# First layer: three of four gate tiles as seven block products beside delta rule and attention, with VectorE's sums placed anew

**Profiler page.** How to read it: one execution, slowest core, us unless ns; L and a number is a source line. 1 busy time by engine, 2 the same in 40 slices (tenths; PEclk the granted TensorE clock), 3 DMA queues, 4 the chain that set the end, 5 groups by cost and what they waited for, 6 DMA issues and landing times.

```text
span 1968.8 us, 27431 instructions
## 1 busy us (share of the span) xinstructions
PE 1662.1 (84%) x12096; PEld 1078.5 (55%) x12096; DVE 613.2 (31%) x1033; ACT 307.8 (16%) x609; POOL 25.9 (1%) x22
## 2 busy tenths in 40 slices
PE   7999999999999999999999966676766666566667
PEld 4988966898799548899885422222222222222222
DVE  2866631465555553366763100000000000000001
ACT  2141413342211122321421000000000000000001
POOL 2000001000000000000100000000000000000000
PEclk9999999999999999999999988887778787878889
DMA  8632280444295225403569999999999999999998
GB/s 313 250 139 87 86 299 15 158 174 159 85 336 171 74 101 203 136 2 83 185 235 380 429 436 426 436 428 435 429 435 429 433 433 429 434 429 435 427 436 336
DMA packets 109574, 558.61 MB, mean 284 GB/s; under 512 B 14312, under 2 KB 49197, under 8 KB 95789
## 3 DMA queue, kind: packets, MB, share of 16 engines
q1 hardware_dynamic: 108857, 556.09, 70.2%
q10 hardware_dynamic: 628, 1.20, 0.2%
HBM read 556.22 MB, written 1.05 MB: 283 GB/s over the span
## 4 chain that ended last, share of the span: by engine, by line
PE 62%; DMA 35%; ACT 1%; DVE 1%; issue 1%; DVEq 0%; SPq 0%; ACTq 0%
DMA ring<-in_w_exp_up 17%; DMA ring<-in_w_exp_down 16%; PE ps L992 9%; PE ps L393 9%; PE ps L2603 7%; PE ps L4398 6%; PE ps L565 4%; PE ps L4350 4%; PE ps L606 4%; PE ps L2849 3%; PE ps L878 2%; PE ps L3428 1%; PE ps L707 1%; DMA ring<-in_w_ada 1%; PE ps L989 1%
## 5 line engine op out<-in xcount | busy, mean ns | idle before, releaser
L4398 PE MATMUL ps<-ring,xn 128*32 128x512 f32 x1984 | 306.4, 772 | 169.3 <-DMA ring<-in_w_exp_up 114.6
L4398 PEld LDWEIGHTS ps<-ring,xn 128*32 128x32 f32 x1984 | 71.0, 136 | 362.6 <-issue 181.7
L4350 PE MATMUL ps<-ring,hT 128*32 128x512 f32 x960 | 146.2, 762 | 104.2 <-DMA ring<-in_w_exp_down 103.8
L4519 DVE TENSOR_TENSOR hT<-hT,ps 128x512 f32<-128x512 f32 x16 | 11.0, 688 | 563.8 <-PE ps L4398 563.8
L393 PE MATMUL ps<-hT,ring 128*128 128x256 f32 x752 | 163.9, 379 | 0.8 <-issue 0.8
L393 PEld LDWEIGHTS ps<-hT,ring 128*128 128x128 f32 x752 | 142.5, 190 | 21.6 <-issue 2.3
L4350 PEld LDWEIGHTS ps<-ring,hT 128*32 128x32 f32 x960 | 34.2, 135 | 205.3 <-DMA ring<-in_w_exp_down 119.1
L4211 PEld LDWEIGHTS ps<-xn,xs 128*128 128x128 f32 x512 | 62.3, 192 | 55.7 <-issue 55.1
L4523 DVE COPY xn<-ps 128x512 f32<-128x512 f32 x16 | 11.1, 691 | 239.9 <-PE ps L4350 239.9
L992 PE MATMUL ps<-hT,ring 128*128 128x128 f32 x672 | 83.2, 278 | 1.2 <-ACT tok L1082 0.8
L992 PEld LDWEIGHTS ps<-hT,ring 128*128 128x128 f32 x672 | 78.3, 192 | 5.1 <-issue 4.9
(11 more groups left out here) (644 smaller groups left out, 2075.8 us busy)
## 6 DMA issues: line engine op xcount, KB each, us to landing
ring<-in_w_exp_gate SPq DMA_DIRECT2D x28, 4096.0 KB, 23.5
ring<-in_w_exp_up SPq DMA_DIRECT2D x28, 4096.0 KB, 25.3
ring<-in_w_exp_down SPq DMA_DIRECT2D x27, 4096.0 KB, 23.4
ring<-in_w_in SPq DMA_DIRECT2D x27, 2048.0 KB, 8.0
ring<-in_w_ffn_in SPq DMA_DIRECT2D x11, 2048.0 KB, 9.1
ring<-in_w_exp_gate SPq DMA_DIRECT2D x7, 2048.0 KB, 10.4
ring<-in_w_ffn_out SPq DMA_DIRECT2D x5, 2048.0 KB, 14.5
ring<-in_w_exp_up SPq DMA_DIRECT2D x5, 2048.0 KB, 12.6
```

The costliest lines, as they stand in the source:

```text
L4350: last = nc.tensor.matmul(k.ps[32 * i:32 * i + 32, Y + h, :], act_t[:, i, j, :], down_row(e, 2 * GATES + j, i, opening)[:, h * BANK:(h + 1 ...
L4398: last = nc.tensor.matmul(hidden_block(j, bank), xe[:, 2 * n + cc, :], hidden_columns(slot(e, q, EFF, opening)[:, cc, :], j), start=n == 0 ...
```

**Starting point.**

| | before |
|---|---|
| median of 3 runs | 1970.09 us (1969.4 to 1974.19) |
| profiled execution | 1970.56 us, span 1968.8 us |
| TensorE busy over the span | 84% |
| VectorE, ScalarE busy | 31%, 16% |
| mean granted TensorE clock, whole span | 0.922 |
| stage of delta rule and attention | about 156 to 247 us |
| in 156 to 190 us: TensorE, VectorE, ScalarE busy | 33.71, 22.05, 2.77 us; granted clock 1.00 |
| in 215 to 237 us: the same | 22.00, 15.32, 7.74 us; granted clock 1.00 |

**Task.**

```python
qkv_dn, z_dn, beta_logit, a_logit, qkv_mb, z_mb, merge_logit = jnp.split(h @ w_in, cuts, axis=-1)
...
o_dn = gated_delta_rule_chunked(l2_normalize(q_dn), l2_normalize(k_dn), v_dn, g, beta)
y_dn = (rms_norm(o_dn, dn_norm_g) * jax.nn.silu(z_dn)) @ w_proj_dn
o_mb = moba_attention(q_mb, k_mb, v_mb)
y_mb = (o_mb * jax.nn.silu(z_mb)) @ w_proj_mb
gate_dn, gate_mb = jnp.split(jax.nn.sigmoid(merge_logit), N_BRANCH, axis=-1)
mixed = (gate_dn * y_dn + gate_mb * y_mb) @ w_out
return x + gate[:, None, :] * rms_norm(mixed, g_post)
```

**Change tried.** The second gate tile goes from `GateFill` to `SevenFill`, which now has three tiles and starts at PSUM bank 2. Its weights are loaded where those of the second plain tile were, in the stage before. VectorE's sums of block tile 0 are placed around the delta rule's chunk products: t1 and t2 right behind the inversion, the first end (c11) between chunk products, t3 and t4 ahead of the first scores' maxima; those of tiles 1 and 2 are placed among the attention. ScalarE's copies and sigmoids are placed anew among the exponentials and the copies of the turned probabilities. The `spend` counts on TensorE stay as they are; a block tile has 28 steps, a plain one 32.

```diff
         pe.wait_ge(rows_done, 3)
-        gates.vector_done(pe, 0, "ends")
+        gates.vector_done(pe, 1, "ends")
...
     def _(sp):
-        issue(k, sp, seven_gates.loads)
+        issue(k, sp, seven_gates.loads[1:])
...
         invert_vector(k, dve, d_t, a21_t, d_x, d_y, d_u, Y(0, 8), whole_done)
 
+        seven_gates.first_sums(k, dve, 0)
         dve.wait_ge(chunk_products, 1)
...
         nc.vector.tensor_copy(u_new(4, 4), four(5))
+        seven_gates.first_end(k, dve, 0)
         dve.wait_ge(chunk_products, 3)
...
+        seven_gates.third_sum(k, dve, 0)
+        seven_gates.fourth_sum(k, dve, 0)
         shift(0)
         shift(1)
         weigh(0)
         weigh(1)
-        seven_gates.first_sums(k, dve, 0)
+        seven_gates.first_sums(k, dve, 1)
         dve.wait_ge(out_root, 1)
...
         last.then_inc(y_ready, 1)
+        seven_gates.ends(k, dve, 0)
+        seven_gates.later_sums(k, dve, 1)
         finish(0)
-        seven_gates.later_sums(k, dve, 0)
-        seven_gates.first_sums(k, dve, 1)
+        seven_gates.first_sums(k, dve, 2)
         shift(2)
         shift(3)
         weigh(2)
         weigh(3)
-        seven_gates.ends(k, dve, 0)
-        seven_gates.later_sums(k, dve, 1)
+        seven_gates.ends(k, dve, 1)
+        seven_gates.later_sums(k, dve, 2)
         finish(1)
         dve.wait_ge(y_turned, 1)
         nc.vector.tensor_copy(yT[:, 0:2, :], k.ps[:, 6, :].rearrange("p (c s) -> p c s", s=S)).then_inc(y_turned, 1)
-        seven_gates.ends(k, dve, 1)
+        seven_gates.ends(k, dve, 2)
...
         fill.copy(k, act, 0)
         fill.copy(k, act, 1)
+        seven_gates.copy_product(k, act, 0, "p1")
         act.wait_ge(out_squares, 1)
         nc.scalar.activation(s.t1, s.t1, ACT.Sqrt, bias=k.const("eps"), scale=1.0 / DN_D).then_inc(out_root, 1)
         exponential(0)
         exponential(1)
-        fill.copy(k, act, 2)
+        seven_gates.copy_product(k, act, 0, "p3")
         copy(0)
         copy(1)
-        fill.copy(k, act, 3)
-        seven_gates.copy_product(k, act, 0, "p1")
-        seven_gates.copy_product(k, act, 0, "p3")
+        seven_gates.copy_product(k, act, 0, "u2")
+        seven_gates.copy_product(k, act, 1, "p1")
+        seven_gates.copy_product(k, act, 1, "p3")
+        seven_gates.sigmoid(k, act, 0)
         exponential(2)
         exponential(3)
-        seven_gates.copy_product(k, act, 0, "u2")
+        seven_gates.copy_product(k, act, 1, "u2")
+        seven_gates.copy_product(k, act, 2, "p1")
         copy(2)
         copy(3)
-        seven_gates.copy_product(k, act, 1, "p1")
-        seven_gates.sigmoid(k, act, 0)
-        seven_gates.copy_product(k, act, 1, "p3")
+        seven_gates.sigmoid(k, act, 1)
+        seven_gates.copy_product(k, act, 2, "p3")
         act.wait_ge(y_turned, 1)
         nc.scalar.copy(yT[:, 2:4, :], k.ps[:, 7, :].rearrange("p (c s) -> p c s", s=S)).then_inc(y_turned, 1)
-        seven_gates.copy_product(k, act, 1, "u2")
-        seven_gates.sigmoid(k, act, 1)
+        seven_gates.copy_product(k, act, 2, "u2")
+        seven_gates.sigmoid(k, act, 2)
...
-    fill = GateFill(k, "first_gates", gates[0:2])
-    seven_gates = SevenFill(k, "first_seven_gates", gates[2:4], sums, earlier=sevens, first_bank=0)
+    fill = GateFill(k, "first_gates", gates[0:1])
+    seven_gates = SevenFill(k, "first_seven_gates", gates[1:4], sums, earlier=sevens, first_bank=2)
...
-    first_projection(..., fill.loads[0:2])
+    first_projection(..., [*fill.loads, seven_gates.loads[0]])
```

More of the change, by code:

```diff
@@ L2056, in first_layer @@
     gates = [(w[0, :, 4104 + n * TILE:4104 + (n + 1) * TILE], k.gates(2, n // 2)[:, n % 2 * 4:n % 2 * 4 + 4, :]) for n in range(4)]
-    fill = GateFill(k, "first_gates", gates[0:2])
-    seven_gates = SevenFill(k, "first_seven_gates", gates[2:4], sums, earlier=sevens, first_bank=0)
+    fill = GateFill(k, "first_gates", gates[0:1])
+    seven_gates = SevenFill(k, "first_seven_gates", gates[1:4], sums, earlier=sevens, first_bank=2)
     s = FirstScratch(k)
-    first_projection(k, s, stream, sevens, sums, (k.narrow_w[:, 0:64].rearrange("p (c n) -> p c n", n=8), k.small[:, :, 0:8], 8, k.w_landed[NARROW]), fill.loads[0:2])
+    first_projection(k, s, stream, sevens, sums, (k.narrow_w[:, 0:64].rearrange("p (c n) -> p c n", n=8), k.small[:, :, 0:8], 8, k.w_landed[NARROW]), [*fill.loads, seven_gates.loads[0]])
     m = Merge(k, "first", [
```

**Effect.** Change in run time: +0.21%.

The changed kernel takes 1975.1 us (median of 13 runs, 1972.73 to 1977.71), the kernel before 1970.09 us (13 runs, 1968.32 to 1974.19). The ratio is 1.0021, with a 95% interval of 1.0014 to 1.0029: slower by about 4 us, less than 0.3%, but clear of noise. By the ratio that is 1974.2 us, and 5.0 us is the difference of the two medians. The profiled execution spans 1973.1 us, against 1968.8.

A forecast was written before the change was run, and what follows sets the result against it. TensorE was taken to bound the kernel where the change acts; -3.0 + 3.1 + 1.5 + 0.5 gave +2.1 us at most, forecast as +1 because later work may take some back: 1971 us, range 1967.5 to 1974.5.

The forecast's parts named there:

- TensorE bounds this stage, and its one gap of 1.46 us goes: Where the change acts, TensorE runs nearly back to back; its only gap, 1.46 us, ended by VectorE, goes as sums move.
- The tile's products fall from 14.0 to 12.5 us, 1.5 less: One gate tile on TensorE: 64 plain products cost 14.0 us, 112 instructions as seven block products 12.5 us, 1.5 us less.
- TensorE stands 3.1 us for the copy of p3, which VectorE's sums and the exponentials hold back: First block tile: its last product waits for ScalarE's p3 copy until 210.1; TensorE arrives at about 207.0 and stands 3.1 us.
- A second stall of 1.5 us behind the sigmoid and its table load: Near the stage's end, the last tile's p3 stands behind a sigmoid with table load (1.06 + 1.28 us); 1.5 us expected.
- The turn of the rows loses its fill, 0.5 us: At the turn of the rows, fill behind it is lost, adding about 0.5 us.
- "The granted clock is 1.00 here, so no clock term enters.": In the stage of the change, the granted clock was taken as 1.00, so the sum had no clock term.
- the +2.1 at most of the sum: Total for the change's stage: -3.0 + 3.1 + 1.5 + 0.5 = +2.1 us at most, some perhaps taken back by later work.
- The loss lies in the stage and, at worst, in the merge and the second layer behind it: Strongest slower way: new stalls delay merge, second layer's weight loads and clock by some us each, giving 1977 us; slower 0.05.

The follow-up runs named there:

- the execution without a clock effect: The changed kernel run once more with nothing altered, beside the kernel before on the same chip: 1975.69 us, ratio 1.0031 (1.0018 to 1.0043).

**Why the prediction was right in its verdict and low in its size.**

The forecast was 1971 us (+1), range 1967.5 to 1974.5, and 0.93 for a change within 0.3%. Measured were 1975.1 us as a median, 0.6 above the range, and +0.21% (0.14 to 0.29) by the ratio, which is 1974.2 us and inside the range. The verdict held, the size was a quarter of what came. That it held is in part luck: the forecast reached only the stage of the change, the late stretch lost 3.6 to 3.8 us more, and the interval's upper end, 0.29%, lies just under 0.3%.

The main cause is twofold, and each part was undone by itself.

- **A late copy on ScalarE.** TensorE stands for 2.48 us because ScalarE's copy of the first block tile's third product (p3) is queued behind two sets of exponentials, which VectorE's sums of weight blocks had put back by 2.1 us. With only this copy put ahead of the exponentials the kernel took 1971.85 us against 1975.69 for the changed kernel on the same chip, and the stage became 0.95 us shorter than before the change.
- **TensorE's longer instruction stream.** The change gives TensorE 98 instructions more. In the third layer, 700 us later, a border between blocks of 256 instructions then falls on another product, where the fetch of the next block comes late: TensorE stands for 0.59 to 0.87 us and then has the lower clock for several microseconds, 3.6 to 3.8 us in three profiles (two of the changed kernel, one with only the copy moved). The kernel before, lengthened at its head by 98 instructions that do no work and otherwise untouched, showed the gap at the same product twice, once with semaphore increments (1973.44 us) and once with small products (1974.86 us), and this stretch was 2.3 us longer each time. With 158 more in the changed kernel, which put the borders back, the stretch took 93.5 and 93.8 us, against 93.34 before the change and 97 with it; the whole times of these two (1981.76 and 1978.62 us) are longer because the added instructions hold the head up.

How much of the 4 us each cause has isn't fixed: the parts read from single profiles (1.5 to 3.2 us in the stage, 3.6 to 3.8 us in the late stretch) add up to more.

Point by point:

- *TensorE bounds this stage, and its one gap of 1.46 us goes.* Right. The gap went.
- *The tile's products fall from 14.0 to 12.5 us, 1.5 less.* A little too hopeful. In the execution without a clock effect the stage is 1.54 us longer; with -1.46 for the old gap, +2.48 and +1.54 for the new ones and +0.08 for the wait at the stage's end, -1.1 us is left for the products.
- *TensorE stands 3.1 us for the copy of p3, which VectorE's sums and the exponentials hold back.* The mechanism was right, the size a little high: 2.48 us.
- *A second stall of 1.5 us behind the sigmoid and its table load.* Right: 1.54 us, with the copy ending at 242.89 and TensorE going on at 242.99. This is read from the trace; no run moved that copy.
- *The turn of the rows loses its fill, 0.5 us.* Too large: TensorE waits 0.34 us there, against 0.26 before.
- *"The granted clock is 1.00 here, so no clock term enters."* This step failed. The clock of 1.00 was read from a stage in which TensorE never stood for more than 1.46 us, while the same sum gave it a gap of twice that. After the gap of 2.48 us the clock fell in two executions of three (about 1.7 us each) and not in the third. The Trainium skill, "TensorE: Matmul & The Clock Gate", section "What's actually happening", says that the clock is gated by how busy the array has been; by that rule a new gap has a price beyond its own length. The two traces with the lower clock agree, 4.83 us for 28 products that take 3.12 at 0.111 us each; in the third they took 3.36 us. In that third execution the stage was 1.54 us longer, within the +2.1 at most of the sum.
- *The loss lies in the stage and, at worst, in the merge and the second layer behind it.* This failed too, and it is the larger miss. The sum had no term for the length of TensorE's program. The merge and the second layer took what they had taken (488.33 and 488.35 us); the other part of the loss, 3.6 to 3.8 us, came out of a stage that the change doesn't touch.

Why the border costs so much at this product is shown up to the fetch: in the five profiles with the late gap the packet of instructions started 3.0 to 3.3 us behind the border before, landed 1.1 us later, and TensorE went on 1.4 to 1.5 us after that. In the three without it (the kernel before, and the two runs with the borders put back) it started 2.3 to 2.4 us behind, and TensorE had 5.51 us of work in the block, not 4.98. What stays open is why the packet starts late. The small loads of the third layer's biases are under way then and the DMA share is over 1 (1.06 in 915 to 918 us, 1.30 in 918 to 921), while with a share under 0.05 around 900 us the packet started 0.7 to 1.8 us behind its border; that it queues behind them fits, but no run moved those loads. How often the clock falls behind the gap of 2.48 us isn't settled by three profiles either.

**What to carry to other kernels.**

When a change queues a small copy on an engine that also does long work for another chain, follow the copy's place in that engine's order to the product that waits for it: here moving one copy of 0.35 us was worth 3.8 us. A gap on TensorE is to be priced with the clock behind it, up to 1.7 us on a gap of 2.48 here. And where a difference of 0.2% stands in a stage whose code is the same, look for gaps of TensorE in the middle of a row of like products and count instructions between them, and set them beside the packets of the instruction queue, before a cause is sought in the data flow.

**What the runs showed of the hardware that was not expected.**

- A fetch of instructions can hold TensorE up. In all eight profiles TensorE's gaps at borders of 256 instructions ended 1.25 to 1.6 us after the packet of 16 KB had landed.
- A stop of 0.59 to 0.87 us among products of 64 columns was followed by the lower clock in all five profiles that have it (0.50 to 0.56 over the worst 3 us of each), and in none of the three without it at this place. So a stop far shorter than the 2.48 us one can cost as much: 2.3 to 3.8 us in all. A stop isn't needed either: in the kernel before the clock fell to 0.50 at 900 us, behind 192 products of 32 columns and 1.7 us ahead of the short gap there.
- A semaphore increment costs TensorE about 0.15 us: 60 more of them moved its first product from 16.69 to 25.84 us. A product of 8 columns is two matmul instructions in the trace, with the same weights loaded anew for each; one took 16.65 / 78 = 0.21 us at a granted clock of 1.00, against 0.111 for one of the block products of 128 columns. Why wasn't tried. Instructions without work are no free way to shift a program.
